# Eight weight blocks cast from float32 in every supertile, a fifth ring buffer, and DMA transposes from supertile 2

**Trace summary.** One profiled execution on the slowest core, in us unless ns is written; L12 is line 12 of the kernel. 1 busy time (PEld: TensorE's weight loads), 2 busy tenths in 40 slices (PEclk: granted clock), 3 DMA queues, 4 the chain that ended last, 5 costly groups with the idle time before them and its releaser, 6 DMA issues.

```text
span 2985.6 us, 47191 instructions; the slowest of 8 cores (2966.8 to 2985.6 us)
## 1 busy us (share of the span) xinstructions
PE 2885.9 (97%) x14336; PEld 1384.0 (46%) x14621; DVE 1905.4 (64%) x4015; ACT 1095.1 (37%) x1695; POOL 435.8 (15%) x448
## 2 busy tenths in 40 slices
PE   8899898999999999999999999999999999999995
PEld 3344444445444444444445444444444445444443
DVE  5456546667476675757667576666757667576654
ACT  2324334244342433424244342433424244342423
POOL 2112111020110201102020110201102020110201
PEclk9899999999999999999999999999999999999998
DMA  9998988757375564745647475564746547374461
GB/s 190 183 191 202 222 207 202 210 203 241 141 223 182 183 215 143 251 159 199 199 161 235 151 227 177 189 198 154 247 156 208 194 161 240 141 240 161 149 198 71
DMA packets 154516, 567.53 MB, mean 190 GB/s; under 512 B 79926, under 2 KB 81464, under 8 KB 94370
## 3 DMA queue, kind: packets, MB, share of 16 engines
q1 hardware_dynamic: 140290, 477.43, 48.4%
q0 software_dynamic: 13984, 87.07, 14.4%
HBM read 543.34 MB, written 58.72 MB: 202 GB/s over the span
## 4 chain that ended last, share of the span: by engine, by line
PE 89%; DMA 8%; DVE 1%; issue 1%; ACT 0%; POOL 0%; DVEq 0%; SPq 0%; ACTq 0%; POOLq 0%
PE bank L414 38%; PE bank L404 24%; PE bank L439 7%; PE bank L523 7%; PE bank L510 5%; DMA ring<-wall 5%; DMA wsc<-ring 2%; PE bank L532 2%; PE bank L497 2%; PE bank L464 1%; PE bank L465 1%; PE bank L473 1%; PE bank L614 1%; PE bank L448 0%; PE bank L422 0%
## 5 line engine op out<-in xcount | busy, mean ns | idle before, releaser
L404 PE MATMUL bank<-ring,hT 128*128 128x512 bf16 x3504 | 788.3, 381 | 26.0 <-DMA ring<-wall 21.1
L414 PE MATMUL bank<-hT,ring 128*128 128x512 bf16 x3490 | 787.2, 380 | 23.8 <-DMA ring<-wall 15.4
L404 PEld LDWEIGHTS bank<-ring,hT 128*128 128x128 bf16 x3584 | 350.1, 98 | 443.9 <-issue 32.4
L414 PEld LDWEIGHTS bank<-hT,ring 128*128 128x128 bf16 x3584 | 350.4, 98 | 432.5 <-issue 27.4
L669 ACT ACTIVATE SQ<-Xr 128x512 bf16<-128x512 f32 x248 | 155.7, 630 | 588.2 <-DVE Xr L1034 507.9
L1201 POOL TENSOR_TENSOR Xr<-Xr,F 128x512 f32<-128x512 f32 x120 | 155.0, 1296 | 907.9 <-DVE F L856 907.9
L414 PE MATMUL bank<-gu,ring 128*128 128x512 bf16 x994 | 234.6, 379 | 3.0 <-DMA ring<-wsc 1.4
L414 PE MATMUL bank<-retT,ring 128*128 128x512 bf16 x1011 | 232.7, 379 | 0.6
L439 PE MATMUL bank<-hT,ring 128*128 128x512 bf16 x1007 | 228.8, 382 | 4.0 <-DMA ring<-wall 1.9
L523 PE MATMUL bank<-hT,ring 128*128 128x512 bf16 x938 | 224.3, 379 | 1.6 <-DMA ring<-wall 0.4
L856 DVE TENSOR_TENSOR F<-bank,F 128x512 f32<-128x512 f32 x120 | 83.0, 692 | 195.2 <-ACT F L702 195.2
(11 more groups left out here) (122 smaller groups left out, 3359.1 us busy)
## 6 DMA issues: line engine op xcount, KB each, us to landing
ring<-wsc SPq DMA_DIRECT2D x336, 1024.0 KB, 6.3
ring<-wall POOLq DMA_DIRECT2D x48, 1024.0 KB, 18.5
Fp<-xt SPq DMA_DIRECT2D x64, 512.0 KB, 6.0
out<-Xr POOLq DMA_DIRECT2D x30, 1024.0 KB, 8.8
Xr<-xt SPq DMA_DIRECT2D x30, 1024.0 KB, 10.3
wsc<-ring SPq DMA_DIRECT2D x24, 1024.0 KB, 16.3
cs<-cstab SPq DMA_DIRECT2D x16, 896.0 KB, 4.9
pT<-pt POOLq DMA_DIRECT2D x16, 256.0 KB, 11.1
```

Of the source, the lines that this page charges most:

```text
L404: ins = h.matmul(o, lhsT=hv[:, kt, chunk(c)], rhs=w[:, kt, :], start=(kt == 0), stop=(kt == 7))
L414: ins = h.matmul(o, lhsT=w[:, kt, chunk(m)], rhs=src[:, kt, :], start=(kt == 0), stop=(kt == 7))
```

**Starting point.**

| | us |
|---|---|
| time, median of 3 runs (2988.86 to 2989.78) | 2988.97 |
| time of the profiled execution | 2987.34 |
| its span, slowest core (others from 2966.8) | 2985.6 |
| TensorE busy | 2885.9 (97%) |
| VectorE busy | 1905.4 (64%) |
| ScalarE busy | 1095.1 (37%) |
| GpSimd busy | 435.8 (15%) |
| share of the chain that ended last | TensorE 89%, DMA 8% |

**Computes.**

```
h = rms_norm(x, g_mixer)
q, k, v, ret_gate, su, sv, sgu_gate, merge_ret, merge_sgu = split(h @ w_in)     # 1024 -> 8192
ret = unit_norm(retention(rotary(q), rotary(k), v)) * silu(ret_gate)           # state carried over chunks of 128
sgu = spatial_gating(gelu(su), gelu(sv), ws, bs) * silu(sgu_gate)
merged = sigmoid(merge_ret) * (ret @ w_ret_out) + sigmoid(merge_sgu) * (sgu @ w_sgu_out)
x = x + merged @ w_out
x = x + sigmoid(rms_norm(x, g_ple) @ w_ple_gate) * (p @ w_ple_proj)
out = rms_norm(x, g_final)
```

**Modification.**

- The ring has 5 buffers in place of 4. Room for it comes from the input tables: the -sin table goes (k's rotation multiplies by -1 and sin), zeta is kept once for each head, and p has one buffer in place of two.
- Blocks 0, 1 (first projection), 10, 11 (retention gate), 12, 13 (first two merge gates), 22 and 23 (PLE gate) never get a bf16 copy: they are loaded from float32 with a cast in all 16 supertiles. Of the others, eight are copied in supertile 0 as before, and eight in supertile 1; none is copied in supertile 2. Casting loads: 24, 16 and 8 in supertiles 0, 1 and 2 as before, then 8 in each where there were none.
- DMA transposes, and the DMA's rows for the spatial bias, begin in supertile 2 in place of 3.
- In supertiles 0 and 1 the next supertile's squares and mean are taken later, among and behind the merge gates, and its normalised h among the branch outputs.
- The first four groups of the first projection are run with the contraction index outermost, in step with the pieces of h.

```
-NRING = 4
+NRING = 5
-COPY_AT = [2, 2, 1, 1, 0, 0, 0, 0, 2, 2, 2, 2, 1, 1, 1, 1, 0, 0, 0, 0, 2, 2, 1, 1]
+NEVER = 99
+COPY_AT = [NEVER, NEVER, 1, 1, 0, 0, 0, 0, 1, 1, NEVER, NEVER, NEVER, NEVER, 1, 1, 0, 0, 0, 0, 1, 1, NEVER, NEVER]
-C_DT, C_XI, C_ZF, C_END = 0, 512, 1024, 1536
+C_DT, C_XI, C_ZF, C_END = 0, 512, 1024, 1028
-T_K, T_COS, T_SIN, T_END = 0, 768, 1280, 1792
+T_K, T_COS, T_SIN, T_END = 0, 512, 1024, 1536
-DMA_TURNS = 3
-BIAS_ROWS = 3
+DMA_TURNS = 2
+LATE_X = 2
+BIAS_ROWS = 2
...
     for s in range(nst):
+        if s == DMA_TURNS:
+            n += 5
...
-        PT = sb("pT", [128, 2, 1024], BF16)
+        PT = sb("pT", [128, 1, 1024], BF16)
...
             for s in range(nst):
                 hv = hTv(s)
-                for m in range(8):
+                if s == 0:
+                    w = blk(0, B_SU0)
+                    h.wait_ge(*slot_in(0, B_SU0))
+                    o = [claim("su", 0, m) for m in range(4)]
+                    for kt in range(8):
+                        h.wait_ge(h_done, kt + 1)
+                        for m in range(4):
+                            ins = h.matmul(o[m], lhsT=w[:, kt, chunk(m)], rhs=hv[:, kt, :], start=(kt == 0), stop=(kt == 7))
+                            if kt == 7:
+                                done(ins, "su", 0, m)
+                for m in range(4 if s == 0 else 0, 8):
                     su(s, m)
...
-                        if s + 1 < nst and (c, hf) == (1, 0):
+                        if LATE_X <= s and s + 1 < nst and (c, hf) == (1, 0):
                             mean_square("a", s + 1)
...
+                if s < LATE_X:
+                    mean_square("a", s + 1)
                 for dt in range(8):
                     h.wait_ge(*evac("mix", s, dt))
...
+                    if s < LATE_X:
+                        for m in ((), (0, 1, 2), (3, 4, 5), (6, 7))[c]:
+                            a_sq(s + 1, m)
...
-                h.tensor_tensor(out=tbv[:, :, 0, :], in0=xv[:, :, 1, :], in1=nsin, op=ALU.mult)
+                h.scalar_tensor_tensor(out=tbv[:, :, 0, :], in0=xv[:, :, 1, :], scalar=-1.0, in1=psin, op0=ALU.mult, op1=ALU.mult)
...
+                    if s < LATE_X and i % 2:
+                        if i == 1:
+                            root("a", s + 1)
+                        h_piece(s + 1, i // 2)
...
             def load_p(s):
-                if s >= 2:
-                    h.wait_ge(*full("ep", s - 2, 7))
+                if s >= 1:
+                    h.wait_ge(*full("ep", s - 1, 7))
...
-                for b in range(B_V + 1, B_MR0):
+                for b in range(B_V + 1, B_RG + 1):
                     behind(s, b)
...
                 for c in range(NCH):
                     ret_root(s, c)
+                    if c == 0:
+                        behind(s, B_RG + 1)
                     behind(s, B_MR0 + c)
```

More of the change, by code:

```diff
@@ L121, in psum_groups @@
         ret = False
+        if s < LATE_X:
+            take(("na", s + 1))
         for i, (br, dt) in enumerate(OUTP):
@@ L266, in build_program @@
         first_half, last_half = sems("first_half", 4), sems("last_half", 4)
-        p_in = sems("p_in", 2)
+        p_in = sem("p_in")
         cs_in = sem("cs_in")
@@ L525, in e_st @@
                 if m == 0:
-                    h.wait_ge(p_in[s % 2], 16 * (s // 2 + 1))
+                    h.wait_ge(p_in, 16 * (s + 1))
                     if s == 0:
@@ L529, in e_st @@
                 o = claim("ep", s, m)
-                pt = v3(PT[:, s % 2], 2, 512)
+                pt = v3(PT[:, 0], 2, 512)
                 for k2 in range(2):
@@ L758, in _ @@
                         evict(("v", s, c, hf), vbuf[:, c, half(hf)], AF.Copy)
-                        if nxt:
+                        if nxt and s >= LATE_X:
                             a_sq(s + 1, 4 * hf + c)
-                if nxt:
+                if nxt and s >= LATE_X:
                     root("a", s + 1)
@@ L890, in k_mul @@
                 k, _ = U[("k", s, c)]
-                t4 = CS[:, T_K:T_COS].rearrange("p (t c f) -> p t c f", t=3, c=4, f=64)
+                t4 = CS[:, T_K:T_COS].rearrange("p (t c f) -> p t c f", t=2, c=4, f=64)
                 tav = Fp[:, c, 0:512].rearrange("p (h t f) -> p h t f", h=4, t=2, f=64)
@@ L894, in k_mul @@
                 cosb = t4[:, 0, c, :].unsqueeze(1).unsqueeze(1).to_broadcast([128, 4, 2, 64])
-                nsin = t4[:, 2, c, :].unsqueeze(1).to_broadcast([128, 4, 64])
                 psin = t4[:, 1, c, :].unsqueeze(1).to_broadcast([128, 4, 64])
@@ L1102, in _ @@
                         out_piece(s - 1, m)
-                    if nxt and m >= 1:
+                    if nxt and m >= 1 and s >= LATE_X:
                         add_square("a", s + 1, m)
@@ L1115, in _ @@
                     ret_a(s, c)
+                    if s < LATE_X:
+                        for m in ((), (1, 2), (3, 4, 5), (6, 7))[c]:
+                            add_square("a", s + 1, m)
                 for i, (br, dt) in enumerate(OUTP):
@@ L1194, in load_p @@
             def load_p(s):
-                if s >= 2:
-                    h.wait_ge(*full("ep", s - 2, 7))
-                h.dma_start(out=v3(PT[:, s % 2], 2, 512), in_=pt_d[s, :, :, :]).then_inc(p_in[s % 2], 16)
+                if s >= 1:
+                    h.wait_ge(*full("ep", s - 1, 7))
+                h.dma_start(out=v3(PT[:, 0], 2, 512), in_=pt_d[s, :, :, :]).then_inc(p_in, 16)
             def x2_piece(s, m):
@@ L1247, in _ @@
                     h.wait_ge(k_roped, 4 * s + c + 1)
-                    h.tensor_tensor(out=kz[:, c, :], in0=hp_k(c), in1=ZFm, op=ALU.mult).then_inc(kz_done, 1)
+                    h.tensor_tensor(out=v3(kz[:, c, :], 4, 128), in0=v3(hp_k(c), 4, 128), in1=ZFm.unsqueeze(2).to_broadcast([128, 4, 128]),
+                                    op=ALU.mult).then_inc(kz_done, 1)
                 for c in range(NCH):
@@ L1409, in _module_constants @@
     XI = np.broadcast_to(xi.T.reshape(1, 512), (128, 512)).astype(f32)
-    ZF = np.repeat(zeta, 128, axis=1).astype(f32)
+    ZF = zeta.astype(f32)
     decay = np.exp(128.0 * log_g).astype(f32)
@@ L1417, in _module_constants @@
     sin = np.sin(ang)
-    tab = np.stack([cos, sin, -sin], 0).reshape(3, 8, 4, 128, half)
+    tab = np.stack([cos, sin], 0).reshape(2, 8, 4, 128, half)
     cstab = np.empty((8, 128, T_END), dtype=f32)
-    cstab[:, :, T_K:T_COS] = tab.transpose(1, 3, 0, 2, 4).reshape(8, 128, 3 * 4 * half)
+    cstab[:, :, T_K:T_COS] = tab.transpose(1, 3, 0, 2, 4).reshape(8, 128, 2 * 4 * half)
     cosT = cos.reshape(8, 512, half).transpose(0, 2, 1)
```

**Predicted.** TensorE was taken to set the time nearly everywhere. From 2988.97 us, −18 us in the first three supertiles and 2 us of waits allowed in the other 13 gave 2973 us, range 2958 to 2994.

**Effect.** Slower: a run takes 3.6% more time than it did.

The changed kernel takes 3109.92 us in the median of 5 runs against 2988.97 us before. The ratio is 1.0364, 95% interval 1.0321 to 1.0407: slower by 3.6%.

The account below looks back on a forecast made before the run.

Parts of the forecast that it names:

- The later supertiles: Other 13 supertiles: four casts ask 27 us against about 28 us of matmuls, so TensorE waits little; 2 us allowed in all.
- DMA cost: Other 13 supertiles: eight casts replacing eight bf16 loads add 29 us of DMA each; share rises from 57.1% to 73%.
- The way to the other side: Spatial-gate projections: casts, x loads and k's transposes meet, 2.5 us per supertile from the third, 33 us, ending near 3004 us.
- The first three supertiles: −18 us: Supertile 0 gains 3 us, supertile 1 5 us, supertile 2 8 us of waits and about 2 us of TensorE's transposes.
- TensorE from 800 us on: From 800 us on TensorE is busy 99.5% of every stretch, so nothing is to be won there.

**Why the prediction was wrong.**

The forecast was 2973 us, faster with a chance of 0.72; measured were 3109.92 us, 3.6% slower.

**The main cause.** Three of the weight blocks (10 to 12) are now cast from float32 in every supertile, and their loads are issued just as two small transfers in series (four row moves of 4 KB, then 16 KB of ones) have to be done before the mixing matmuls may start. Beside the casts these land late (the ones 7.6 us after issue in a supertile looked at, within 3.1 us without casts beside them), and TensorE of the slowest core waits 100.0 us in 14 supertiles (56 to 77 us on the others). After such a gap it first runs at 1.2 GHz: 3.7 us at a granted clock of 0.50 and 5.3 us at 0.86 in the gap looked at, so about 2.6 us lost, an estimate. Its busy time grew by 23.7 us in all. Three runs show it. Holding the casts back until the ones had landed, with every cast kept, brought the kernel to 2992.94 us, ratio 1.0017 to the kernel before. Doing away with the small transfers, with the casts where they were, gave 2997.54 us. Leaving only the four casts that are issued away from the mixing gave 2991.64 us. In all three the wait was gone wherever casts and small transfers did not meet; the last still had one wait of 13.3 us, in supertile 2, where they do.

**The later supertiles: the failed step.** "Four casts in a row ask for 27 us while four blocks of matmuls take about 28 us, and the ring is four blocks ahead, so TensorE should wait little; I allow 2 us in all." The first half held: neither in the changed kernel nor with the casts held back was a weight waited for between 800 and 2600 us. The conclusion did not follow, for the weights are not the only thing that TensorE waits for from the DMA: in place of the 2 us, the slowest core waited 90.3 us for ones in these 13 supertiles (100.0 less 9.7 in supertile 2). I worked out whether the casts would be in time, and never asked what else would be in the engines with them; the row moves and the ones, which the diff touches through the supertile in which they begin, are in no term of the sum. The sum itself gave the warning: casts that ask for 27 us out of 28 leave the engines no time for anything else.

**DMA cost.** The prediction put eight more casts at 29 us of DMA per supertile and the share at 73%. From 800 to 2600 us it measured 0.68 in the changed kernel and 0.72 with the casts held back, up from 0.58; 0.14 of a supertile of 179 us is 25 us. That was near, and it misled: a share of 0.7 is an average, while it was 0.99 to 1.02 in the 14 us around the mixing.

**The way to the other side.** The prediction's strongest way to a loss was that casts, x loads and k's transposes meet around the spatial-gate projections, with 2.5 us per supertile, 3004 us in all. Place and kind were right, and the party that suffers was not. The size was too small almost threefold: 7.1 us of wait per supertile on the slowest core, and the clock on top. x did land late (16.5 in place of 5.8 us), which cost little: from 800 to 2600 us TensorE waited for its squares once, 1.8 us.

**The first three supertiles: −18 us.** The prediction took 8 us off supertiles 0 and 1, for an earlier start, later squares and a fifth ring buffer, and 10 us off supertile 2. This term failed too. With the old copy plan put back, and so with all the rest of the change, the kernel took 2988.91 us, ratio 0.9993. Where the time went is seen from the issue of the tables' load (cs<-cstab), which comes once in every supertile, after k's transposes. Medians of the 8 cores of the profiled executions, us:

| | before | changed | old copy plan back | casts held back |
|---|---|---|---|---|
| issue in supertile 2 | 461.5 | 470.8 | 470.0 | 470.7 |
| from there to the issue in supertile 3 | 192.8 | 188.4 | 191.9 | 180.0 |
| from there to the issue in supertile 14 | 1964.5 | 2030.4 | 1964.8 | 1967.6 |

By the first row every kernel with the change is 8 to 9 us behind by then, where 8 us were to be won (single cores 455.0 to 467.8 us before, 463.1 to 473.5 us changed). On the slowest core the waits for weights up to 470 us did fall, from 32 to 16 us. But those for x's squares rose from 3.2 to 10.2 us, with two new ones of 2.5 us in supertiles 0 and 1, where the change takes the next x's squares later. Those for the retention's state rose from 2.1 to 11.5 us, and one for Bp of 1.8 us is new. Which part of the change brought these is not settled by these runs. By the second row supertile 2 won 13 us where the ones were not waited for, more than the 10 forecast. Its row moves, which begin one supertile earlier than before, met its casts in the changed kernel and with the old copy plan (waits of 9.7 and 13.6 us), and that ate most of it. The third row has the loss.

**What is left with the casts held back.** The 9 us lost and the 13 us won nearly cancel, so 2992.94 us is no gain over the kernel before. Its slowest core lost another 13.6 us between the issues in supertiles 3 and 14, of which 10.8 us are waits for the state, which the kernel before did not have there. In the longest of them the store that the held casts delay (29.4 us to landing) held up SyncE's queue.

**TensorE from 800 us on.** The prediction had it busy 99.5% of every stretch. The last one, 2800 to 2986 us, was busy for 153.37 of 186 us; the change does not aim at it.

**How the small transfers are delayed.** With casts in flight the ones were issued 5.2 us after the last row move, and 1.2 us without, though the casts are issued by GpSimd and the row moves by SyncE. The Trainium skill, "DMA: Bandwidth & Descriptors", section "Issuing engines are not separate DMA queues", says that transfers run on the same 16 engines and interleave whoever started them; the trace agrees. The Trainium skill, "DMA: Bandwidth & Descriptors", section "Queues, rings and completion order", has each engine go round its queues packet by packet. By that rule a small transfer need not wait for a whole cast. The runs do not decide it: the ones landed after 7.6 us in one supertile and after 14.9 us in another, when one cast took 10.7 us in the median.

The Trainium skill, "DMA: Bandwidth & Descriptors", section "Why a DMA increments its semaphore by 16 and not by 1", ties the number of engines to the slowest dimension of the access pattern, and for the ones that dimension is 2 partitions, so that all their packets would go through two engines, each taking turns with casts. No run here shows on how many engines they ran.

**What to carry to other kernels.**

Before traffic is added to a kernel that computes most of the time, list every transfer that the compute engine waits for with little slack, the few-KB ones first, and look at what will be in flight in the same ten microseconds. The mean DMA share did not tell here. A chain of small dependent transfers paid the delay at both links. Where bulk loads have slack, as these had, let them wait on the small transfer's semaphore: here this one wait took the ratio to the kernel before from 1.0364 to 1.0017. Then look at what the held loads meet instead, here the store of the result.

**What the runs showed of the hardware.**

- A casting load from float32 holds the engines about twice as long as a bf16 load of the same landed size: 6.4 us a MB while they are full (22.9 MB in 73.4% of 200 us), against 3.0 us a MB for the queue with the bf16 loads (32.61 MB in 53.0% of 184 us).
- Small transfers suffer far out of proportion to their size: 16 KB of ones over two partitions landed within 3.1 us beside no cast, after 7.6 us behind two casts (a third was issued 3.7 us after the ones), and after 14.9 us behind three casts issued in the 9 us before it. In all three cases x loads were issued right behind them; in the last, two copies of weights to DRAM were too. The chain of the run with the old copy plan put back:
```profile
480.50 7.36 DMA v<-vbuf
487.92 14.87 DMA vbuf<-ones
```
- A store of 1 MB (out<-Xr, GpSimd's queue) landed in 8.3 us in the median before, in 11.7 us in the changed kernel, and in 29.6 us where the casts of blocks 10 to 12 were held back and so came nearer to it (in a supertile looked at, the last of them 9.8 us ahead of the store, against 18.5 us in the changed kernel).
- TensorE went to a granted clock of 0.50 after a gap of 4.7 us in an otherwise full supertile, and was at 1.00 again within 9 us of work.
